# The end of attention in a two-block transformer kernel: up-projection, branch product and gate inputs reordered

**Profile.** One profiled execution on the slowest core, in us unless ns is written; L12 is line 12 of the kernel. 1 busy time (PEld: TensorE's weight loads), 2 busy tenths in 40 slices (PEclk: granted clock), 3 DMA queues, 4 the chain that ended last, 5 costly groups with the idle time before them and its releaser, 6 DMA issues.

```text
span 2905.0 us, 34935 instructions
## 1 busy us (share of the span) xinstructions
PE 2804.1 (97%) x13382; PEld 2321.1 (80%) x13382; DVE 1602.1 (55%) x2156; ACT 1168.1 (40%) x1855; POOL 724.0 (25%) x604
## 2 busy tenths in 40 slices
PE   8898999999999989999999999999999999999998
PEld 6676888888877768878888788888887779888887
DVE  5787446334267874464543786555434468555532
ACT  5576234222245663242122555333222348432222
POOL 2464113314014641134041240122200014122210
PEclk9999999999999999999999999999999989999999
DMA  4011322322221102223232212223232210122232
GB/s 140 30 44 33 99 94 82 101 94 97 100 80 37 37 30 95 94 86 104 94 101 95 78 57 70 95 96 101 95 108 95 87 44 1 59 102 94 95 102 100
DMA packets 73974, 235.70 MB, mean 81 GB/s; under 512 B 9136, under 2 KB 17600, under 8 KB 73824
## 3 DMA queue, kind: packets, MB, share of 16 engines
q1 hardware_dynamic: 72624, 230.26, 23.8%
q0 software_dynamic: 928, 3.27, 0.4%
q10 hardware_dynamic: 272, 0.06, 0.0%
HBM read 228.31 MB, written 2.10 MB: 79 GB/s over the span
## 4 chain that ended last, share of the span: by engine, by line
PE 86%; DVE 8%; ACT 3%; issue 1%; POOL 1%; DMA 1%; SPq 0%; POOLq 0%; DVEq 0%; ACTq 0%
PE bank L2116 27%; PE bank L2118 26%; PE bank L2117 26%; PE bank L2547 2%; PE bank L2364 1%; DVE STAT L1772 1%; DMA RAWW<-weights 1%; DVE X L1671 1%; DVE WL L1642 1%; DVE UL L1659 1%; DVE FF L1666 1%; ACT WH L1282 1%; PE bank L2451 1%; DVE PHL L1647 0%; PE bank L2307 0%
## 5 line engine op out<-in xcount | busy, mean ns | idle before, releaser
L1642 DVE TENSOR_TENSOR WL<-RAWW,WH 128x1024 fp32r<-128x1024 f32 (+2 forms) x421 | 569.8, 1357 | 740.4 <-ACT WH L1282 740.2
L2116 PE MATMUL bank<-UH,WH 128*128 128x512 f32 (+2 forms) x1968 | 768.5, 390 | 33.6 <-DVE UL L1659 11.7
L2117 PE MATMUL bank<-UL,WH 128*128 128x512 f32 (+2 forms) x1968 | 759.5, 386 | 0.0
L2118 PE MATMUL bank<-UH,WL 128*128 128x512 f32 (+2 forms) x1968 | 759.4, 386 | 0.0
L1282 ACT ACTIVATE WH<-RAWW 128x1024 fp32r<-128x1024 f32 (+2 forms) x424 | 431.3, 1027 | 393.8 <-DMA RAWW<-weights 393.1
L2116 PEld LDWEIGHTS bank<-UH,WH 128*128 128x128 f32 (+1 forms) x1968 | 371.4, 189 | 119.5 <-issue 22.3
L2117 PEld LDWEIGHTS bank<-UL,WH 128*128 128x128 f32 (+1 forms) x1968 | 371.7, 189 | 75.1 <-issue 2.4
L2118 PEld LDWEIGHTS bank<-UH,WL 128*128 128x128 f32 (+1 forms) x1968 | 371.6, 189 | 75.1
L2116 PE MATMUL bank<-HH,WH 128*128 128x512 f32 (+1 forms) x576 | 210.8, 366 | 0.0
L2118 PE MATMUL bank<-HH,WL 128*128 128x512 f32 (+1 forms) x576 | 210.5, 365 | 0.0
L2117 PE MATMUL bank<-HL,WH 128*128 128x512 f32 (+1 forms) x576 | 210.5, 365 | 0.0
(11 more groups left out here) (363 smaller groups left out, 4703.2 us busy)
## 6 DMA issues: line engine op xcount, KB each, us to landing
RAWW<-weights SPq DMA_DIRECT2D x424, 512.0 KB, 3.5
X<-x SPq DMA_DIRECT2D x8, 256.0 KB, 5.5
FF<-tables POOLq DMA_DIRECT2D x2, 1024.0 KB, 7.5
U<-S5U SPq DMA_DIRECT2D x32, 64.0 KB, 2.0
out<-FF SPq DMA_DIRECT2D x16, 128.0 KB, 1.8
GEL<-U SPq DMA_DIRECT2D x64, 16.0 KB, 1.8
S5B<-s_b POOLq DMA_DIRECT2D x1, 512.0 KB, 4.6
S5C<-s_c POOLq DMA_DIRECT2D x1, 512.0 KB, 3.9
```

Source lines behind the costliest of these rows:

```text
L1642: dve.tensor_tensor(slot_words(WL, c % SLOTS, size), slot_words(RAWW, c % SLOTS, size), f32(slot_words(WH, c % SLOTS, size)), ALU.subtract ...
L2116: nc.tensor.matmul(out_, w[0], x_[0], start=start, stop=False, **how)
L2117: nc.tensor.matmul(out_, w[0], x_[1], start=False, stop=False, **how)
L2118: return nc.tensor.matmul(out_, w[1], x_[0], start=False, stop=stop, **how)
```

**Old kernel.**

| what | value |
| --- | --- |
| time, median of 3 runs | 2907.62 us (2907.4 to 2910.92) |
| the profiled execution: its own time, its span | 2906.96 us, 2905.0 us |
| TensorE matmul busy | 2804.1 us (97%) |
| TensorE weight load busy | 2321.1 us (80%) |
| VectorE, ScalarE, GpSimd busy | 1602.1 us (55%), 1168.1 us (40%), 724.0 us (25%) |
| mean granted TensorE clock | 0.989 |
| chain of work that ended last | PE 86%, DVE 8%, ACT 3% |

**Computes.**

```python
def token_mixer(u, w_in, ...):
    z = u @ w_in
    qa, ka, va, cq, ckv, kr, gl = jnp.split(z, SPLIT_POINTS, axis=-1)
    ...
    ya = blocked_attention(qa, ka, va, 1.0 / math.sqrt(GQA_HEAD_DIM))
    qb = (rmsnorm(cq, q_a_norm_g) @ w_q_up).reshape(b, s, MLA_HEADS, MLA_QK_DIM)
    q_rope = apply_axial_rope(q_rope, cos_b, sin_b)
    kvb = (rmsnorm(ckv, kv_a_norm_g) @ w_kv_up).reshape(...)
    ...
    yb = blocked_attention(qb, kb, vb, 1.0 / math.sqrt(MLA_QK_DIM))
    gates = jax.nn.sigmoid((gl + b_gate).astype(jnp.float32)).astype(u.dtype)
    g_a, g_b = gates[..., :D_MODEL], gates[..., D_MODEL:]
    merged = g_a * (ya @ w_branch_a) + g_b * (yb @ w_branch_b)
    return merged @ w_o

def first_block(x, ...):
    for l in range(DEPTH):          # two layers
        u = rmsnorm(x, pre_mix_g[l])
        x = x + rmsnorm(token_mixer(u, ...), post_mix_g[l])
        h = rmsnorm(x, pre_ffn_g[l]) @ w_ffn_up[l]
        x = x + rmsnorm(jnp.square(jax.nn.relu(h)) @ w_ffn_down[l], post_ffn_g[l])
    return x
```

**Change tried.** The last latent head's up-projection and query rotation come one step earlier in the attention pipeline, while the copy of its keys and values stays at its step, and the transpose of its values comes one step later. The first product of branch a is issued ahead of the last head's values, into another bank. The gate input is remade in four parts (tiles 0 to 3, 4 and 5, 6, 7) as the tiles come free, and two weight cuts are issued inside attention.

```diff
@@ linear: the early product, its bank, and one more weight cut @@
+    early = after.get("early")
...
-        if pieces:
+        if early and x == early[0]:
+            early[1].k, mm[x].early = mm[x], True
+            mm[x].ring = AHEAD
+        if early and x == 0:
+            mm[x].bank = NORM_BANKS[0]
+        elif pieces:
             mm[x].bank = NORM_BANKS[x % pieces]
...
-            plan.cut_to(done_of(mm[x]) + (0 if x == singles - 1 and after.get("hold") else 1))
+            plan.cut_to(done_of(mm[x]) + (0 if x == singles - 1 and after.get("hold") else 2 if early and x == early[0] - 1 else 1))
@@ attention_steps @@
-def attention_steps(plan, latents):
+def attention_steps(plan, latents, branch):
...
+    first = [(HEADS - 1) * KT - 2 + h * KT - (h == HEADS - 1) for h in range(HEADS)]
...
+        last = h == 2 * HEADS - 1
         if 0 <= h < 2 * HEADS and phase == 3:
+            if last:
+                plan.add("regain_part", n=part.n, keys=(7,), gain=0, u=2 * HEADS - 1)
             plan.add("att_out_hi", h=h, pv=h)
...
+        for m in range(HEADS):
+            if x == first[m] + 5:
+                plan.add("turn_out", **rotations[m])
+                plan.add("turn_low", **rotations[m])
...
+        if x == n + 4:
+            plan.steps.append(branch)
+
         if 0 <= h < 2 * HEADS and phase < 3:
-            plan.add("att_values", "pv" if phase == 2 else "", h=h, keys=((0, 1), (2,), (3,))[phase])
+            keys = ((0, 1), (2,), (3,))[phase]
+            plan.add("att_values", "pv" if phase == 2 else "sh" if last else "", h=h, keys=keys)
...
+        if h == 2 * HEADS - 2 and phase == 3:
+            part = plan.add("regain_part", "n:8", keys=(0, 1, 2, 3), gain=0)
+        elif last and phase < 2:
+            plan.add("regain_part", n=part.n, keys=((4, 5), (6,))[phase], gain=0, x=phase)
         latents(x)
...
+            if phase == 0:
+                mms[m] = plan.add("mla_mm", "c j:2", h=m, kt=[None])
+                plan.cut_to(mms[m].c + 1)
+            if x == (m + HEADS - 1 + 2) * KT - 1 + (m == HEADS - 1):
+                plan.add("mla_v", "b vh", h=m, j=mms[m].j)
+            if phase == 1:
+                evs[m] = plan.add("mla_evac", "rot", h=m, j=mms[m].j, done=mms[m].c)
...
+            if phase == (2 if m == HEADS - 1 else 1):
+                keys_at = plan.add("mla_evac_kv", "mk", h=m, j=mms[m].j)
+            if phase == (3 if m == HEADS - 1 else 2):
+                plan.add("mla_k", h=m, mk=keys_at.mk, j=mms[m].j)
+        if x in (n - 5, n):
+            plan.cut_to(mms[HEADS - 1].c + (2 if x < n else 3))
@@ plan_layer @@
-    attention_steps(plan, latents)
-    plan.add("regain", "n:8", gain=0)
+    branch = Step("branch")
+    attention_steps(plan, latents, branch)
...
-    linear(plan, jobs, dict(evac=gates_and_branches))
+    linear(plan, jobs, dict(evac=gates_and_branches, early=(2, branch)))
@@ ScalarE @@
-                elif kind == "regain":
-                    gains(l, st, LP[:, l, st.gain:st.gain + DT])
+                elif kind == "regain_part":
+                    if st.x is not None:
+                        act.wait_ge(shed.sem, shed.after(l, st.x))
+                    elif st.u is not None:
+                        act.wait_ge(pv.sem, pv.after(l, st.u))
+                    for k in st.keys:
+                        act.activation(UH[:, k, :], X[:, k, :], ACT.Copy, scale=LP[:, l, st.gain + k:st.gain + k + 1]
+                                       ).then_inc(uh.sem, 1)
@@ VectorE @@
-                elif kind == "regain":
-                    gained_rest(l, st, LP[:, l, st.gain:st.gain + DT])
+                elif kind == "regain_part":
+                    for k in st.keys:
+                        tile_rest(l, st.n, k, LP[:, l, st.gain:st.gain + DT])
@@ TensorE @@
-                elif kind == "mm":
+                elif kind == "branch":
+                    linear_job(l, st.k, None)
+                elif kind == "mm" and not st.early:
                     n = state["n"]
+                    if st.rhs == "yb":
+                        pe.wait_ge(y_l.sem, y_l.after(l, 2 * HEADS - 1))
...
+                    elif st.sh is not None:
+                        ins.then_inc(shed.sem, 1)
```

More of the change, by code:

```diff
@@ L116, in __init__ @@
                  so=None, sp=None, stat=None, sums=None, t=None, tb=None, turn_before=None, u=None, up=None,
-                 v=None, v2=None, version=None, vh=None, os=None, om=None, what=None, x=None, z=None, tl=None, ph=None, pair=None, post=None, pieces=None, woven=None, frees=None):
+                 v=None, v2=None, version=None, vh=None, os=None, om=None, what=None, x=None, z=None, tl=None, ph=None, pair=None, post=None, pieces=None, woven=None, frees=None, sh=None, early=None):
         self.kind, self.a, self.add, self.at, self.b, self.c, self.cg, self.cn = kind, a, add, at, b, c, cg, cn
@@ L127, in __init__ @@
         self.tl, self.ph, self.pair, self.post, self.pieces, self.woven, self.frees = tl, ph, pair, post, pieces, woven, frees
+        self.sh, self.early = sh, early
 class Plan:
@@ L240, in done_of @@
     return mm.c + len(mm.kt) - 1
-def attention_steps(plan, latents):
+def attention_steps(plan, latents, branch):
     n = 2 * HEADS * KT
-    mm = ev = None
-    value_j = {}
+    first = [(HEADS - 1) * KT - 2 + h * KT - (h == HEADS - 1) for h in range(HEADS)]
+    mms, evs, rotations = {}, {}, {}
     for x in range(n + 8):
         h, phase = divmod(x - KT - 4, KT)
+        last = h == 2 * HEADS - 1
         if 0 <= h < 2 * HEADS and phase == 3:
+            if last:
+                plan.add("regain_part", n=part.n, keys=(7,), gain=0, u=2 * HEADS - 1)
             plan.add("att_out_hi", h=h, pv=h)
[L253 to L256, removed]
+        for m in range(HEADS):
+            if x == first[m] + 5:
+                plan.add("turn_out", **rotations[m])
+                plan.add("turn_low", **rotations[m])
         if x < n:
@@ L262, in attention_steps @@
             plan.add("att_transpose", u=x - 3, h=(x - 3) // KT, t=(x - 3) % KT)
-        h, phase = divmod(x - KT - 4, KT)
+        if x == n + 4:
+            plan.steps.append(branch)
         if 0 <= h < 2 * HEADS and phase < 3:
-            plan.add("att_values", "pv" if phase == 2 else "", h=h, keys=((0, 1), (2,), (3,))[phase])
+            keys = ((0, 1), (2,), (3,))[phase]
+            plan.add("att_values", "pv" if phase == 2 else "sh" if last else "", h=h, keys=keys)
         if 4 <= x <= n + 3:
@@ L290, in attention_steps @@
-        if 0 <= m < HEADS and phase == 3:
-            plan.add("turn_rest", **rotation)
+        for m in range(HEADS):
+            phase = x - first[m]
+            if phase == 4:
+                rotations[m]["b"] = plan.add("turn", "b", **rotations[m]).b
+                plan.add("turn_sine", **rotations[m])
+        for m in range(HEADS):
+            phase = x - first[m]
+            if phase == 0:
[5 more added lines that the diff above has]
+                evs[m] = plan.add("mla_evac", "rot", h=m, j=mms[m].j, done=mms[m].c)
+                rotations[m] = dict(what="mla", h=m, rot=evs[m].rot, j=evs[m].j, rows=QK)
+            if phase == 2:
+                plan.add("turn_in", **rotations[m])
+                plan.add("turn_high", **rotations[m])
+            if phase == 3:
+                plan.add("turn_rest", **rotations[m])
+            if phase == (2 if m == HEADS - 1 else 1):
+                keys_at = plan.add("mla_evac_kv", "mk", h=m, j=mms[m].j)
+            if phase == (3 if m == HEADS - 1 else 2):
+                plan.add("mla_k", h=m, mk=keys_at.mk, j=mms[m].j)
@@ L878, in build @@
         probs_h, probs_l = signal("probs_h", "u"), signal("probs_l", "u", 2)
+        shed = signal("shed", "sh")
         pv, y_h, y_l = signal("pv", "pv"), signal("y_h", "pv"), signal("y_l", "pv")
@@ L1295, in factor @@
                 act.activation(dst, dst, ACT.Exp, scale=-0.5).then_inc(rstd.sem, 1)
-            def gains(l, st, gain):
-                for k in range(DT):
-                    act.activation(UH[:, k, :], X[:, k, :], ACT.Copy, scale=gain[:, k:k + 1]).then_inc(uh.sem, 1)
             def square_for_pool(l, a, src, cols=WHOLE):
@@ L1347, in step @@
                                    ).then_inc(bank_free.sem, 1)
+                elif kind == "mla_evac_kv":
                     act.activation(KVF[:, st.h % 2, :], BANK[(st.j + 1) % 2][:], ACT.Copy).then_inc(bank_free.sem, 1)
@@ L2281, in step @@
                 kind = st.kind
-                if kind in ("norm", "regain"):
+                if kind in ("norm", "regain_part"):
                     state["n"] = st.n
-                elif kind == "mm":
+                elif kind == "branch":
+                    linear_job(l, st.k, None)
+                elif kind == "mm" and not st.early:
                     n = state["n"]
+                    if st.rhs == "yb":
+                        pe.wait_ge(y_l.sem, y_l.after(l, 2 * HEADS - 1))
```

**Predicted.** TensorE was taken to carry the time, with three waits a layer: 5.3 us gained, less 0.3 and 0.8 us, leaves 4.2 us, or 8.4 in two layers, plus a little for softmax steps: 2899 us, range 2894 to 2904.

**Effect.** Change in run time: +0.19%.

The changed kernel takes 2915.75 us (median of 12 runs, 2914.49 to 2919.28); the kernel before, run beside it, takes 2909.52 us (12 runs, 2905.29 to 2914.2). The ratio is 1.0019, with a 95% interval of 1.0011 to 1.0027: slower by about 6 us, where some 8.5 us less had been forecast.

A forecast was written before the change was run, and what follows sets the result against it.

The forecast's parts named there:

- The up-projection brings the last head's queries forward by a step: End of each first-block layer's attention: queries come about a step sooner, closing 1.5 of TensorE's 2.15 us wait for them.
- The value transposes a step later: Last head's values in attention: the prediction has no term for this move, so it counts as nothing.
- Two weight cuts move into the softmax: 2.35 us of VectorE work moves from gate stage into attention; 0.3 us a layer charged for the first, nothing for the second.
- The gate input remade in parts: Tiles 0 to 3 remade during the branch product and last values, removing the 2.31 us wait for the first tile.
- The early branch product fills the wait of 1.49 us: Twelve matmuls, estimated at 2.8 us, more than fill TensorE's wait for the second-last head's output to be stored.
- the second gate's bank costs some 0.8 us: Second branch product follows second gate product in the same bank, waiting for its eviction: 0.69 us, with signals some 0.8.
- The way to slower that the prediction named: Cuts and gate tiles run ahead of softmax work; waits move, 1.5 us a layer lost: 2910.6 us; slower had chance 0.05.

**Why the prediction was wrong.**

The main cause of the outcome is the last head's up-projection, moved a step sooner, with the transposes of that head's values, which the move puts a step later. Alone this makes the kernel 8.55 us slower (ratio 1.0031, 1.0018 to 1.0043); put back in the changed kernel, with all else kept, the time is 2909.25 us, 1.19 us under the kernel before, where the changed kernel is 6.23 us over it. Of the other parts, the gate input in parts gives 8.85 us, and the two weight cuts take 5.43 us of it back. Where a part is also told by a stretch below, that is the time from the second-last head's up-projection to the first branch-b product in one profiled execution.

- **The up-projection brings the last head's queries forward by a step: 1.5 us a layer credited. This is the step that failed.** The prediction looked at the chain that makes the queries, and saw it start sooner. It did not ask what the up-projection's 3.5 us of TensorE work had been covering where they stood. They lay between two scores, and in that time the other engines did a softmax and finished the second-last head's queries, which were ready 0.17 us before they were needed. With the up-projection gone from there, TensorE waits 2.07 us for those queries. The last head's wait of 2.15 us did not go either: VectorE still sat 2.20 us before that head's queries, now with a softmax behind it, and TensorE waited 2.49 us for the probabilities. Credited with 3.0 us in two layers, the move cost 8.55 us alone, and 7.4 us in the changed kernel against the same kernel with it put back.
- **The value transposes a step later: not in the sum.** The prediction put them at nothing, without a reason. At their old step these transposes gave TensorE work ahead of a wait for probabilities. In the changed kernel that wait is 1.09 us, with the move put back 0.66 us; and the second weight cut stands behind the copy of their result, so that TensorE waits 2.25 us there instead of 0.83. By the first layers' traces that is 1.8 us a layer, as much as the move adds ahead of the last two heads. With the move alone it is 0.9 us, against 2.1 us ahead of the heads. No run parts the two, so how the 8.55 us divide stays open.
- **How the order makes the wait.** Issuing the second-last head's rotation ahead of the up-projection, in a kernel with this move alone, left 1.92 us of wait and took 9.92 us more than the kernel before: the rotated queries were ready, but their copies stood behind the softmax of scores that came after the up-projection. ScalarE copied the queries 4.7 us after GpSimd had them ready (236.36 to 241.06), and only once the copies ahead were done. With the copies ahead of that softmax too, the wait was gone and the time 6.9 us less, part of which goes with the clock. By the Trainium skill ("PSUM — Partial Sum Buffer", section "Engine vs sequencer instructions") the queues of ScalarE, VectorE and GpSimd are strictly first in, first out. This trace agrees for ScalarE.
- **Two weight cuts move into the softmax: 0.3 us a layer charged.** Mis-sized. With the gate parts in place, adding the two cuts cost 5.43 us by the medians, 2.7 us a layer, and 2.1 us a layer in the profiled stretch. The first cut holds VectorE twice, while it waits for ScalarE's half (0.52 us) and while it cuts (1.23 us), with the next softmax behind it. VectorE was not full there (busy 9.9 of the 12 us from 250 to 262 us in the kernel before), which points to the place in its order as what costs. The second was thought free because it comes after the last scores, but transposes of the last head were still to be fed: TensorE waits 0.82 us for them.
- **The gate input remade in parts: 2.31 us a layer.** Right in mechanism, and low: the wait is gone, and the parts alone gave 8.85 us, of which the stretch shows 2.9 and 2.8 us a layer. The other 3 us are not shown; a candidate stands in the last section.
- **The early branch product fills the wait of 1.49 us, and the second gate's bank costs some 0.8 us.** Both are in the trace: the last values start with no wait, and the second branch product waits 0.83 us for the eviction. What is left of it, 0.7 us a layer by forecast, is too small for the medians (2.2 us slower, with overlapping intervals); the stretch shows 0.8 us a layer faster, in an execution that was the fastest of its ten.
- **The way to slower that the prediction named, each wait moved instead of closed, 2910.6 us,** has the right sign and one of the right parts: it laid the loss on the cuts, which did run ahead of the softmax, and on the gate tiles, which gained. It has no word on the up-projection, and slower was given 0.05.

**What to carry to other kernels.**

Before moving work to an earlier place on the busiest engine, ask what it covers where it stands: a block of matmuls between two steps of a software pipeline can be the time in which the other engines catch up. Follow a moved chain through every engine's order to its end, since one copy that stands behind a later step's softmax undoes an earlier start. Put every piece that goes with a move into the sum. And a change in several parts is worth taking apart: here one part alone gives 8.85 us, and another takes 8.55 us.

**What the runs showed of the hardware.**

A wait of about 2 us was often followed by a lower TensorE clock, and not always. In the kernel before, the wait of 2.15 us in the first layer left the granted clock at 1.00, while the equal wait in the second layer was followed by matmuls at the lower level (0.74 from 1060 to 1064 us). In the changed kernel both layers show it. Its busy times by stretch of 4 us, first layer (stretch, length, busy time of PE, PEld, DVE, ACT and POOL with instructions, granted clock, DMA share, GB/s):

```profile
236.00:240.00 4.00, 3.71 (x23) 2.88 (x21) 2.48 (x5) 2.34 (x5) 2.03 (x2) 1.00 0.40 131
240.00:244.00 4.00, 2.22 (x8) 1.52 (x8) 2.71 (x6) 2.27 (x6) 1.80 (x3) 0.76 0.01 2
244.00:248.00 4.00, 4.00 (x19) 3.25 (x18) 3.72 (x8) 2.98 (x7) 2.95 (x3) 0.82 0.00 0
```

The 0.76 and 0.82 are means over both levels, 2.4 and 1.2 GHz. The wait ended at 241.78, and from there to the second group of values at 245.29 it took 3.51 us, against 2.72 us (238.44 to 241.16) at the full clock before: 0.8 us on top of the wait. The Trainium skill ("TensorE: Matmul & The Clock Gate", section "What's actually happening") says that the throttled clock is the default and activity lifts it. The traces agree in that each drop here follows a wait.

With the up-projection moved alone, the first layer dropped three times and the second twice, and the first layer's stretch was 2.1 us longer than the second layer's (70.58 against 68.46 us). One of the drops has a clear price. Behind the 2.31 us wait for the first gate tile, the first gate product took 5.77 us in the kernel before, at a granted clock of 1.00 (271.37 to 277.14, and the same within 0.01 us in the second layer). With the up-projection moved alone the clock fell behind that wait in both layers, and the product took 7.15 us, 1.4 us more (277.26 to 284.41, and the same within 0.01 us in the second layer).

It fell there in all six layers of the three profiled kernels with the up-projection move and no gate parts, and in neither layer of the kernel before. Where it falls in other executions of the kernel before, the gate parts save it too, some 2.8 us in two layers; that would be the 3 us which the stretch does not show, and it is not shown here.
